# A modulation chunk moved from TensorE's column groups to VectorE during the first input projection

**Profiler page.** One profiled execution on the slowest core, in us unless ns is written; L12 is line 12 of the kernel. 1 busy time (PEld: TensorE's weight loads), 2 busy tenths in 40 slices (PEclk: granted clock), 3 DMA queues, 4 the chain that ended last, 5 costly groups with the idle time before them and its releaser, 6 DMA issues.

```text
span 1439.4 us, 25053 instructions
## 1 busy us (share of the span) xinstructions
PE 1407.3 (98%) x9905; PEld 1353.2 (94%) x9905; DVE 903.1 (63%) x1429; ACT 534.1 (37%) x798; POOL 400.5 (28%) x273
## 2 busy tenths in 40 slices
PE   6999999999999999999999999999999999999997
PEld 4888889999999999999999977999999999999997
DVE  4448869897966478785775787369744323444333
ACT  5436862533231123232242587344233112232322
POOL 0264002153440033433205800214433101323321
PEclk9999999999999999999999999999999999999999
DMA  9752005253535334335423200224323312222321
GB/s 315 248 178 80 1 2 161 81 166 106 164 121 162 94 117 145 120 120 153 120 58 86 63 1 2 59 89 132 104 79 90 87 57 67 73 73 73 101 61 74
DMA packets 198158, 147.05 MB, mean 102 GB/s; under 512 B 4400, under 2 KB 187448, under 8 KB 197048
## 3 DMA queue, kind: packets, MB, share of 16 engines
q1 hardware_dynamic: 196592, 144.27, 32.8%
q10 hardware_dynamic: 1480, 1.57, 0.3%
HBM read 142.94 MB, written 2.88 MB: 101 GB/s over the span
## 4 chain that ended last, share of the span: by engine, by line
PE 87%; DVE 7%; ACT 2%; issue 2%; SPq 1%; DMA 1%; DVEq 0%; ACTq 0%
PE pair L1468 68%; PE pair L1484 7%; PE pair L1865 3%; PE pair L1910 3%; PE pair L1879 2%; DVE mod_acc L1050 1%; DVE in_lo L1116 1%; DVE norm_t L1106 1%; SPq L414 1%; DVE conv L1390 1%; DMA w_first<-in_w_mod_dram 1%; DVE w_lo L1027 1%; DVE small L1328 1%; PE pair L1768 1%; PE pair L1720 1%
## 5 line engine op out<-in xcount | busy, mean ns | idle before, releaser
L1468 PE MATMUL pair<-in_hi,w_hi 128*128 128x384 f32 x1728 | 396.1, 310 | 0.2
L1468 PE MATMUL pair<-in_lo,w_hi 128*128 128x384 f32 x1728 | 394.7, 309 | 0.0
L1468 PE MATMUL pair<-in_hi,w_lo 128*128 128x384 f32 x1728 | 392.7, 308 | 0.0
L1390 DVE SCALAR_TENSOR_TENSOR conv<-pair,vec,conv 128x127 f32<-128x127 f32 x352 | 168.7, 541 | 193.4 <-ACT conv L935 192.9
L1468 PEld LDWEIGHTS pair<-in_hi,w_hi 128*128 128x128 f32 x1728 | 265.4, 189 | 5.6 <-issue 2.2
L1468 PEld LDWEIGHTS pair<-in_lo,w_hi 128*128 128x128 f32 x1728 | 265.6, 189 | 0.0
L1468 PEld LDWEIGHTS pair<-in_hi,w_lo 128*128 128x128 f32 x1728 | 263.6, 188 | 0.0
L636 POOL TENSOR_TENSOR silu_a<-silu_a,conv 128x640 f32<-128x640 f32 x44 | 113.0, 2567 | 534.2 <-DVE conv L1390 534.2
L935 ACT ACTIVATE conv<-pair,vec 128x640 f32<-128x640 f32 x88 | 77.8, 886 | 407.5 <-PE pair L1468 405.3
L1027 DVE TENSOR_TENSOR w_lo<-w_raw,w_hi 128x1024 fp32r<-128x1024 f32 (+1 forms) x148 | 195.7, 1322 | 38.4 <-ACT w_hi L658 37.9
L658 ACT ACTIVATE w_hi<-w_raw 128x1024 fp32r<-128x1024 f32 (+1 forms) x82 | 96.9, 1182 | 287.1 <-PE pair L1468 270.5
(11 more groups left out here) (205 smaller groups left out, 1775.5 us busy)
## 6 DMA issues: line engine op xcount, KB each, us to landing
w_raw<-in_w_up_dram SPq DMA_DIRECT2D x88, 512.0 KB, 3.8
mod_raw<-in_w_mod_dram SPq DMA_DIRECT2D x64, 512.0 KB, 4.4
w_raw<-in_w_down_dram SPq DMA_DIRECT2D x32, 704.0 KB, 4.6
w_raw<-in_w_in_dram SPq DMA_DIRECT2D x20, 512.0 KB, 4.2
w_first<-in_w_mod_dram SPq DMA_DIRECT2D x16, 512.0 KB, 8.8
w_raw<-in_w_out_dram SPq DMA_DIRECT2D x16, 512.0 KB, 4.1
mod_raw<-in_w_mod_dram SPq DMA_DIRECT2D x4, 1024.0 KB, 5.1
mod_acc<-in_w_mod_dram SPq DMA_DIRECT2D x4, 1024.0 KB, 5.0
```

What stands on the lines that cost most here:

```text
L1390: ins = dve.scalar_tensor_tensor(out=conv[:, s, d0:d1], in0=up_result(g, j, s)[:, d0 + sh:d1 + sh], scalar=v(L, V_TAP[t], s * NF + g * FG ...
L1468: ins = pe.matmul(dst[:, a:e], w[:, s, k, :], rhs[:, kk, a:e], start=first and r == 0, stop=last and r == 2)
```

**Old kernel.**

| | value |
|---|---|
| median of three runs | 1441.57 us |
| span of the profiled execution | 1439.4 us |
| time of that stretch in which the input projection of layer 0 runs after its first three tiles | about 59 to 122 us |
| PE busy, share of the span | 1407.3 us, 98% |
| VectorE (DVE) busy | 903.1 us, 63% |
| ScalarE (ACT) busy | 534.1 us, 37% |
| GpSimd (POOL) busy | 400.5 us, 28% |
| granted TensorE clock, 56 to 128 us | 1.00 |
| DMA share, 56 to 128 us | 0.51 |
| VectorE / GpSimd busy, 56 to 128 us (72 us) | 37.94 / 43.06 us |

**Reference program.**

```python
def modulation(cond, w_mod, b_mod):
    m = jax.nn.silu(cond) @ w_mod + b_mod
    return jnp.split(m[:, None, :], N_MOD, axis=-1)

def trunk_layer(x, cond, ctx_k, ctx_v, p):
    sh1, sc1, gt1, sh2, sc2, gt2 = modulation(cond, p['w_mod'], p['b_mod'])
    h = rms_norm(x, p['norm1_g']) * (1.0 + sc1) + sh1
    q, k, v, u = mixer_projections(h, p['w_in'], p['q_norm_g'], p['k_norm_g'])
    ...                                  # attention and pooling mixer
    x = x + gt1 * mix
    h2 = rms_norm(x, p['norm2_g']) * (1.0 + sc2) + sh2
    x = x + gt2 * conv_ffn(h2, p['w_up'], p['conv_w'], p['conv_b'], p['w_down'])
```

**Change tried.** Chunk 3 leaves TensorE. Its weight rows are loaded into a new buffer `shift_raw`, which lies where `k_hi` lies, and VectorE multiplies and accumulates them into `mod_acc`, two blocks in each of the tiles 3 to 6, then sums them in `shift_part_sums`. A matmul with `fold` finishes the sum. TensorE's column groups keep chunk 2 with 256 columns each; both of its load buffers are now in `mod_raw`. ScalarE's write of `k_hi` waits for the accumulation, and the loads of chunk 4 wait for the transposes.

```diff
-        second_place = [t[:, :, :].rearrange("p s d -> p (s d)") for t in (mod_raw, mod_acc)]
-        second_rows = mod_acc[:, 0, 0:512]
+        second_rows = mod_raw[:, 0, 0:256]
...
+                with ExitStack() as shift:
+                    shift_raw = sb("shift_raw", [P, 2, D], at=shift)
                 k_hi = sb("k_hi", [P, KV // HD, T + PAST], F32R, at=own)
...
             def load_second(k):
-                if k == 0:
+                if k < 2:
                     sp.wait_ge(s_xsq, NT)
-                elif k == 1:
-                    sp.wait_ge(s_fcol, NK // 2)
                 else:
                     sp.wait_ge(s_second, k - 1)
-                sp.dma_start(second_place[k % 2], w_mod[0, k * P:(k + 1) * P, 2 * D:4 * D]).then_inc(s_sld[k % 2], 16)
+                sp.dma_start(mod_raw[:, k % 2, :], w_mod[0, k * P:(k + 1) * P, 2 * D:3 * D]).then_inc(s_sld[k % 2], 16)
+
+            def load_shift(k):
+                if k < 2:
+                    sp.wait_ge(s_lin, 3)
+                else:
+                    sp.wait_ge(s_shacc, 2 * (k - 1))
+                sp.dma_start(shift_raw[:, k % 2, :], w_mod[0, k * P:(k + 1) * P, 3 * D:4 * D]).then_inc(s_shld[k % 2], 16)
...
                 for n in range(N_IN):
+                    if L == 0 and n == 2:
+                        for k in range(2):
+                            load_shift(k)
                     if L == 0 and 2 <= n < NK:
                         load_second(n)
+                        load_shift(n)
                     if n + 4 < N_IN:
                         load_in(L, n + 4)
...
                 if L == 0:
                     sp.wait_ge(s_second, NK)
+                    sp.wait_ge(s_st, 1)
                     for s in range(2):
                         load_mod(4, s, s)
...
-                        act_e.activation(second_rows, pair[3][:, 512:1024], ACT.Copy).then_inc(s_srow, 1)
+                        act_e.activation(second_rows, pair[3][:, 512:768], ACT.Copy).then_inc(s_srow, 1)
...
                         act_e.wait_ge(s_pk, L + 1)
+                        if L == 0:
+                            act_e.wait_ge(s_shacc, 2 * NK)
                         for g in range(KV // HD):
...
+            def shift_unit(k):
+                dve.wait_ge(s_shld[k % 2], 16 * (k // 2 + 1))
+                for ci in range(2):
+                    if k == 0:
+                        dve.tensor_scalar(mod_acc[:, ci, :], shift_raw[:, 0, :], cond[:, ci, 0:1], None,
+                                          ALU.mult).then_inc(s_shacc, 1)
+                    else:
+                        dve.wait_ge(s_shacc, 2 * k + ci - 1)
+                        dve.scalar_tensor_tensor(out=mod_acc[:, ci, :], in0=shift_raw[:, k % 2, :], scalar=cond[:, ci, k:k + 1],
+                                                 in1=mod_acc[:, ci, :], op0=ALU.mult, op1=ALU.add).then_inc(s_shacc, 1)
+
+            def shift_part_sums():
+                dve.wait_ge(s_shacc, 2 * NK)
+                dve.tensor_reduce(mod_part[:, :, :].rearrange("p i b -> p (i b)"),
+                                  mod_acc[:, :, :].rearrange("p i (b r) -> p (i b) r", r=QUAD), AX_X, ALU.add,
+                                  apply_transpose=True).then_inc(s_shpart, 1)
...
                     if IN_Q < n < N_IN - 1:
                         q_low(n - IN_Q)
+                    if L == 0 and 3 <= n < 7:
+                        for k in range(2 * n - 6, 2 * n - 4):
+                            shift_unit(k)
+                        if n == 6:
+                            shift_part_sums()
...
                 for j in range(4):
-                    ins = pe.matmul(pair[3][j * QUAD:(j + 1) * QUAD, 512:1024], cond_cols[:, k, :],
-                                    second_place[k % 2][:, j * 512:(j + 1) * 512], start=k == 0, stop=k == NK - 1)
+                    ins = pe.matmul(pair[3][j * QUAD:(j + 1) * QUAD, 512:768], cond_cols[:, k, :],
+                                    mod_raw[:, k % 2, j * 256:(j + 1) * 256], start=k == 0, stop=k == NK - 1)
...
                         pe.wait_ge(s_srow, 1)
-                        for t in range(4):
-                            ins = pe.transpose(pair[3][:, 512 + t * P:512 + (t + 1) * P], second_rows[:, t * P:(t + 1) * P], ident)
-                        ins.then_inc(s_st, 1)
+                        for t in range(2):
+                            pe.transpose(pair[3][:, 512 + t * P:512 + (t + 1) * P], second_rows[:, t * P:(t + 1) * P], ident)
+                        pe.wait_ge(s_shpart, 1)
+                        pe.matmul(pair[3][:, 768:768 + 2 * D // QUAD], fold, mod_part[:, :, :].rearrange("p i b -> p (i b)"),
+                                  start=True, stop=True).then_inc(s_st, 1)
```

More of the change, by code:

```diff
@@ L275, in build @@
         s_srow, s_st = sem("second_rows_copied"), sem("second_transposed")
+        s_shld, s_shacc, s_shpart = [sem(f"shift_loaded{i}") for i in range(2)], sem("shift_accumulated"), sem("shift_part_summed")
         s_xupd, s_sq, s_ss, s_ss0 = sem("x_updated"), sem("squares_ready"), sem("squares_summed"), sem("sum_cleared")
@@ L1060, in mod_part_sums @@
                     dve.wait_ge(s_mred, C - 4)
+                else:
+                    dve.wait_ge(s_st, 1)
                 dve.tensor_reduce(mod_part[:, :, :].rearrange("p i b -> p (i b)"),
@@ L1069, in mod_finish @@
                 L, ch = C // N_MOD, C % N_MOD
-                if C < 4:
+                if C == 2:
                     dve.wait_ge(s_st, 1)
-                    bank = pair[3][:, 512:1024]
+                    bank = pair[3][:, 512:768]
                     for ci in range(2):
[L1075 to L1078, removed]
-                else:
-                    dve.wait_ge(s_mred, C - 3)
+                        sums = bank.rearrange("p (t j r) -> p j t r", t=2, j=4)[:, :, :, ci]
+                        ins = dve.tensor_tensor(mod[:, L, ch, ci, :].rearrange("p (j t) -> p j t", j=4), sums,
+                                                v(L, V_BMOD, ch * NK, NK).rearrange("p (j t) -> p j t", j=4), ALU.add)
+                else:
+                    if C > 3:
+                        dve.wait_ge(s_mred, C - 3)
+                    else:
+                        dve.wait_ge(s_st, 1)
+                    folded = pair[3][:, 768:] if C == 3 else pair[2][:, MODP:]
                     for r in range(P // QUAD):
                         rows_ = slice(r * QUAD, (r + 1) * QUAD)
-                        sums = pair[2][rows_, MODP:MODP + 2 * D // QUAD].rearrange("p (i k r) -> p i k r", i=2, r=P // QUAD)
+                        sums = folded[rows_, 0:2 * D // QUAD].rearrange("p (i k r) -> p i k r", i=2, r=P // QUAD)
                         bias = vec[rows_, L, V_BMOD[0], V_BMOD[1] + ch * NK:V_BMOD[1] + (ch + 1) * NK]
```

**Forecast.** TensorE was taken to bound the kernel through the ten input-projection tiles. From 1441.6 us, 4 us came off for TensorE and 6 us were added for VectorE's backlog: 1443.5 us, range 1438 to 1448 us.

**Effect.** Change in run time: +1.1%.

The changed kernel takes 1456.50 us (median of four runs, 1456.29 to 1457.45); beside it the kernel before took 1441.11 us (1440.19 to 1445.55). The ratio is 1.0106, with a 95% interval from 1.0094 to 1.0117: 15.4 us slower, where 1443.5 us and at most 1448 us had been forecast.

The account below looks back on a forecast made before the run.

Parts of the forecast that it names:

- half the columns save half the time: Input projection on TensorE: column-group calls of 1.00 us halve with 256 columns; eight calls give back about 4 us.
- 1441.6 - 4 + 6: Forecast sum: old time, minus 4 us for TensorE, plus 6 us for VectorE's backlog, given as 1443.5 us.
- VectorE's backlog: Before the attention: VectorE's lateness, entered as 6 us in place of TensorE's end; pool_low some 4 us late, attention about 2.
- The price of VectorE's work: Sixteen operations over 128x1024: 27 us at 1.67 us each, 21 us at an undisturbed 1.3; partial sums some 2.3 us more.
- The first two tiles that carry it have room: Input projection: VectorE fits the new work in its first two tiles; the third is full until about 93 us.
- Units 6 and 7 with the sums: VectorE before pool_low: 8 to 9 us of work, plus lateness of 4 to 5 us, against 9.1 us idle.
- About 1.5 us is absorbed by waits: Before the attention: waits for ScalarE and the pooled products absorb about 1.5 us of VectorE's lateness, leaving some 2 us.
- Nothing after it takes that back or adds to it: After the attention starts some 2 us late, the rest of the kernel neither recovers nor adds lateness.
- The forecast's way to a faster kernel: Accumulations near 1.3 us, backlog gone before pool_low, TensorE keeps 4 us: 1437.8 us; chance 0.12 for faster by over 0.3%.
- TensorE is early and waits: Around pool_low: TensorE is 2 to 4 us early and waits, while pool_low comes some 4 us late.

**Why the prediction was wrong.**

The main cause: VectorE, which had room in this stage only on average (37.94 of 72 us busy), became the chain of the whole stage, and it did so because its new accumulations ran at nearly half speed beside GpSimd. One accumulation over 128x1024 takes 1.27 us alone and 2.3 us beside GpSimd; the sixteen operations of the eight blocks (two for each block, called a unit here) took 29.9 us and the partial sums 2.3 us. With most of GpSimd's work beside them left out, and the last load issued earlier, the changed kernel took 1439.79 us (0.9983 of the kernel before). With the load early and GpSimd's work whole it took 1454.60 us (1.0093), and the kernel before with GpSimd's work narrow 1440.92 us (0.9994). So with that load early the change cost 13.7 us beside GpSimd's full work and nothing beside its narrow work; the earlier load had given back 1.9 us. That GpSimd's narrow results also come sooner was not separated from this, but in the changed kernel VectorE waited for GpSimd nowhere in the stage, and what shrank there was the length of its own instructions: the sixteen operations from 30.8 to 18.9 us.

Step by step:

- TensorE is the bound before the change, and half the columns save half the time: right. A call fell from 1.00 to 0.57 us on the chain, eight of them 3.4 us, where 4 us had been put.
- The sum itself: 1441.6 - 4 + 6 is 1443.6 and not 1443.5, and 4 us off the old time is 1437.6 and not 1437.8. These slips are too small to matter. The term that failed in it is VectorE's backlog: `pool_low`, VectorE's work just ahead of the attention, was put 4 us late and the attention 2 us; `pool_low` came 13.9 us late.
- The price of VectorE's work, 21 to 27 us and 2.3 us for the sums: too low. For the upper end an average of 1.67 us was taken from accumulations elsewhere, which mixes the two speeds. In this stage most ran at the slow one (median 2.296 us), and the group cost 29.9 us. The mean was the wrong number to carry over; what counted was what GpSimd does at the place where the work is put.
- "The first two tiles that carry it have room": this is the first step that failed. The first had it; in the second, units 2 and 3 took 7.96 us and a w_lo behind them 2.62 in place of 1.29 us, so that the key norm's reciprocal started at 90.94 in place of 86.66 us. Units 4 and 5 took 7.93 us more, and the w_lo of tile 8 came 9.5 us late where 4 to 5 had been put (with a w_lo at about 102 us, which is 5.4).
- Units 6 and 7 with the sums, forecast at 8 to 9 us against 9.1 us of idle time: they took 4.51 + 2.48 + 2.31 us, and a wait of 3.70 us for the last load that had not been foreseen, 13.0 us in all. Its issue stood in one queue behind a weight load that waited for the late w_lo, so the lateness delayed the load and the load the work. 9.5 + 13.0 - 9.1 is 13.4 us; `pool_low` came 13.9 us late.
- "About 1.5 us is absorbed by waits": it was not. `pool_low` came 13.9 us late, and the first tile of the output projection at 222.55 in place of 208.23 us, 14.3 us late.
- "Nothing after it takes that back or adds to it": this failed too, by smaller amounts. The kernel is 14.35 us late until the attention of the second layer begins. There an operation of VectorE on 128x1 elements falls beside one of GpSimd's rotary products, and takes 1.18 in place of 0.18 us; behind it the lateness is 15.4 us. First the kernel before, then the changed one:

```profile
823.39 0.18 DVE L1334 TENSOR_TENSOR small<-small,rq 128x1 f32<-128x1 f32 x1
```

```profile
837.74 1.18 DVE L1376 TENSOR_TENSOR small<-small,rq 128x1 f32<-128x1 f32 x1
```

- The forecast's way to a faster kernel, that TensorE keeps its 4 us once the backlog is gone: no run bears it out. With narrow accumulations and the last load earlier, the first tile of the output projection started at 205.49 us, 2.7 us earlier than before the change, and still the time was that of the kernel before (1441.75 us, 0.9997 of it). In its trace the lead shrinks by 1.0 us at the same 128x1 operation of the second layer, and by 1.4 us in a wait of TensorE for a w_lo further on that the kernel before does not have. With GpSimd narrow 1.1 us were kept (1439.79 against 1440.92 us), and the intervals of the two ratios overlap.
- "TensorE is early and waits", so that its saving is lost behind VectorE: right in kind. With its groups made 512 columns wide again the kernel took 1457.47 us, 1.0 us more than the 1456.50, for 3.4 us of extra work. TensorE's waits of 9.4 us for w_lo, and the lower clock behind them, look like the loss but are not: with w_lo ordered ahead of the accumulations they fell to 1.8 us, TensorE waited 6.5 us for ScalarE instead, and the kernel still took 1454.58 us. With GpSimd's work narrow and the load early they were gone, and so was the loss.

The late load and the work hide each other. The load issued earlier was worth 1.9 us alone, the accumulations cut to 64 columns 8.4 us alone, and both together 14.8 us (1441.75 us, and 0.9997 of the kernel before). So it would be as wrong to call the load a side cost of 2 us as to give it the 7.2 us that were left with narrow accumulations: it matters as soon as the work in front of it shrinks.

The Trainium skill, in SBUF — State Buffer, section Who interferes with whom, says that VectorE and GpSimd share one pair of SBUF ports and that this pair is an exclusive lock, and that an instruction of VectorE with two SBUF inputs contends with one of GpSimd that reads SBUF. The traces agree in kind: 2.3 us beside GpSimd against 1.27 us alone, and GpSimd's rotary product of 1.3 us took 1.8 to 2.3 us in the same stretches. Accumulations of 64 columns bear it out from the other side: they took 0.27 us at the least and up to 1.33 us in the stage, which is 1.06 us more, most of one instruction of GpSimd (1.29 us alone).

**What to carry to other kernels.**

Before work moves to an engine with idle time, lay it into that engine's timeline instruction by instruction at the place where it will stand, and price it with what the neighbouring engine does in that stretch: an average of 1.67 us stood for 1.27 and 2.3 us. Idle time that stands behind a wait counts only if the new work does not make its own waits, such as a load whose issue queues behind what the work delays. When two costs lie in a row, take each away alone and both together before giving either its share.

**What the runs showed of the hardware.**

- VectorE and GpSimd held each other up by about the length of one instruction. Made narrow to 64 of 512 columns, GpSimd's rotary products still took 0.9 to 1.3 us beside VectorE's accumulations of 1.28 us, and 0.32 us where VectorE was not in the way; the accumulations hardly suffered (median 1.279 us). So in these runs the short instructions lost most, and with both long both lost: 2.3 in place of 1.27 us on VectorE, 1.8 to 2.3 in place of 1.29 us on GpSimd.
- The product with a scalar over 128x1024, with one SBUF tensor as input, slowed as well: 0.75 us alone, 1.78 us beside GpSimd.
- After a wait of 6.5 us TensorE's granted clock was 0.50 in the window from 102 to 112 us, the 1.2 GHz level, and the tile behind it took 9.35 in place of 7.24 us. In the kernel where w_lo went first the same window showed 0.83, and 122 to 132 us 0.75. The Trainium skill, in TensorE: Matmul & The Clock Gate, lists 1.2 GHz as the idle level and 2.4 GHz as the busy one; the granted clocks of 0.50 and 1.00 agree. What the lower clock cost at the end was not measured by itself.
- In the changed kernel three loads of 512 KB were issued from 107.30 to 108.35 us, and the last of them, for the eighth block of chunk 3, took 7.0 us to land, against a median of 4.3 us for the eight loads of that chunk.
